# Hybrid decoder step: three banks for the within-block products, other positions for table turns and u products, ScalarE copies in the output projection

**Profiler page.** One profiled execution on the slowest core, in us unless ns is written; L12 is line 12 of the kernel. 1 busy time (PEld: TensorE's weight loads), 2 busy tenths in 40 slices (PEclk: granted clock), 3 DMA queues, 4 the chain that ended last, 5 costly groups with the idle time before them and its releaser, 6 DMA issues.

```text
span 1179.5 us, 18396 instructions; the slowest of 8 cores (1168.3 to 1179.5 us)
## 1 busy us (share of the span) xinstructions
PE 974.6 (83%) x6248; PEld 507.7 (43%) x6248; DVE 824.2 (70%) x1174; ACT 587.3 (50%) x1073; POOL 394.5 (33%) x342
## 2 busy tenths in 40 slices
PE   2768887366776777678788889999999999999997
PEld 1334444233333444334444445455555555444443
DVE  5868898778696787788847769886766766422322
ACT  3766567755456677767862234444444344211111
POOL 4424344157752534345300068980012210000000
PEclk9989998567987878978898989999999999999999
DMA  9575775157899989869546998996229992222231
GB/s 194 120 254 191 247 227 151 37 103 131 148 210 229 254 217 232 198 171 253 148 161 210 239 237 211 237 208 108 37 58 163 163 174 54 91 108 107 107 111 51
DMA packets 60633, 193.18 MB, mean 164 GB/s; under 512 B 9808, under 2 KB 19536, under 8 KB 51840
## 3 DMA queue, kind: packets, MB, share of 16 engines
q0 software_dynamic: 29520, 133.22, 51.4%
q1 hardware_dynamic: 31024, 58.80, 15.9%
HBM read 228.50 MB, written 25.42 MB: 215 GB/s over the span
## 4 chain that ended last, share of the span: by engine, by line
PE 53%; DVE 14%; DMA 12%; issue 9%; ACT 8%; POOL 3%; SPq 0%; ACTq 0%; DVEq 0%; another core or an unknown queue 0%; POOLq 0%
PE opx L2001 14%; PE opx L1908 8%; PE opx L1913 6%; PE optr L1913 6%; PE fpa L1908 4%; PE opx L1766 3%; DMA s_kt<-cache_k,s_idx 3%; PE psO L1395 3%; DMA wup<-w_up 3%; DVE s_kt L131 2%; DMA o_kp<-qkf 2%; PE pqk L309 2%; ACT eE L1445 2%; DVE l_sc L132 2%; PE pvu L323 1%
## 5 line engine op out<-in xcount | busy, mean ns | idle before, releaser
L1445 ACT ACTIVATE eE<-psS 128x1024 bf16<-128x1024 f32 (+3 forms) x160 | 141.4, 895 | 45.0 <-PE psS L1383 18.7
L2001 PE MATMUL opx<-wdb,mT 128*128 128x512 bf16 (+1 forms) x748 | 161.7, 379 | 1.7 <-DVE cbuf L1957 1.7
L1395 PE MATMUL psO<-vA,eE 128*128 128x129 bf16 x1088 | 107.8, 249 | 53.8 <-ACT eE L1445 50.4
L1395 PEld LDWEIGHTS psO<-vA,eE 128*128 128x128 bf16 x1088 | 79.3, 111 | 91.2 <-issue 89.8
L1908 PE MATMUL opx<-hn2T,wup 128*128 128x412 bf16 (+1 forms) x584 | 113.9, 337 | 1.1 <-DMA wup<-w_up 0.9
L2001 PEld LDWEIGHTS opx<-wdb,mT 128*128 128x128 bf16 (+1 forms) x748 | 72.5, 97 | 90.8 <-issue 2.5
L1927 ACT ACTIVATE cbuf<-opx,f_cvb,f_cvw 128x410 f32<-128x410 f32 (+1 forms) x73 | 50.5, 692 | 117.7 <-PE opx L1908 109.9
L1913 PE MATMUL opx<-hn2T,wup 128*128 128x410 bf16 (+1 forms) x448 | 86.9, 336 | 0.0
L2008 ACT ACTIVATE djunk<-dxt 128x1024 bf16<-128x1024 f32 (+1 forms) x17 | 18.0, 1057 | 137.7 <-DVE dxt L2016 137.7
L2016 DVE TENSOR_TENSOR dxt<-dxt,opx 128x1024 f32<-128x1024 f32 (+1 forms) x17 | 20.8, 1221 | 91.5 <-PE opx L2001 91.5
L1913 PE MATMUL optr<-hn2T,wup 128*128 128x410 bf16 (+1 forms) x432 | 83.8, 336 | 0.0
(11 more groups left out here) (346 smaller groups left out, 1916.3 us busy)
## 6 DMA issues: line engine op xcount, KB each, us to landing
wup<-w_up POOLq DMA_DIRECT2D x38, 512.0 KB
xt<-xp SPq DMA_DIRECT2D x16, 512.0 KB, 9.3
oxt<-xp SPq DMA_DIRECT2D x16, 512.0 KB, 5.8
xscr<-oxt SPq DMA_DIRECT2D x16, 512.0 KB, 8.7
dxt<-xscr SPq DMA_DIRECT2D x16, 512.0 KB, 3.3
o_yp<-dxt SPq DMA_DIRECT2D x16, 512.0 KB, 2.6
wdb<-w_down POOLq DMA_DIRECT2D x22, 256.0 KB, 12.7
winb<-w_in POOLq DMA_DIRECT2D x4, 1024.0 KB, 12.9
```

The lines of the kernel that those rows point to most:

```text
L1395: a = pe.matmul(accO(i), lhsT=eE[m % 2][:, c, qt * 128:(qt + 1) * 128], rhs=vA[:, kb, h, :], start=first, stop=(kb == 4 * QB + qt), skip_g ...
L1445: act.activation(out=eE[m % 2][:, :, qlo:512], in_=bank["qk", m, 0][:, :, qlo:512], func=AF.Exp, scale=0.125)._wait_ge(s_qk, 2 * m + 2).th ...
L2001: m = pe.matmul(px[i % 2][:n, hf, :], lhsT=mT[:, fc, c0:c0 + n], rhs=wdb[:, fc, hf * 512:(hf + 1) * 512], start=(fc == 0), stop=(fc == NFC ...
```

**Old kernel.**

| | us |
|---|---|
| median of 3 runs | 1185.94 |
| lowest, highest | 1185.94, 1280.84 |
| the profiled execution's own time | 1181.04 |
| its span on the slowest core | 1179.5 |

**Computes.**

```python
hn = rmsnorm(x, norm_mix)
proj = hn @ w_in                                  # 1024 -> q | k | v | u, 512 each
q, k = rope_partial(q, pos), rope_partial(k, pos)
o = rmsnorm(diff_attend(q, k, v), subln_g)        # samples: keys and values gathered by page_table
z, hT_re, hT_im = ssm_mixer(u, h0_re, h0_im, ...) # 32 groups of 16 channels, 64 complex states, D u, GELU, GLU
x = x + concat(o, z) @ w_o
h = rmsnorm(x, norm_ffn) @ w_up
x = x + (silu(conv3(h[:, :2816])) * h[:, 2816:]) @ w_down
y = rmsnorm(x, final_norm)
# outputs: y, k, v, the last SSM states, the last conv rows, for prompt and samples
```

**Modification.** In the entry stage the fourth weight block and the mask are asked for earlier, the load of the fifth position's x rows waits for the third weight block, later x rows are asked for one position later, the first query's way through DRAM follows the first stores at once, the first two key gathers wait for the fourth weight block, the key steps, powers and spreads stand at other positions, and the u products follow positions 4, 8, 12 and 16 instead of 6, 9, 12 and 16. In the scan stage the within-block products go over three PSUM banks instead of one, the first `act_last` comes between the copies, and the third and fourth tables are built at scans 4 and 8 instead of 2 and 6 (VectorE) and 5 and 9 instead of 4 and 8 (ScalarE). In the output projection the copy to hn2T moves from VectorE to ScalarE, and a key's multiplication and reduction stand two tiles apart.

```diff
--- before.py
+++ after.py
@@ -99,6 +99,14 @@
     g.dve.tensor_copy(out=f2(g.idx), in_=g.k_pff[:, 0:n])._wait_ge(o.h, o.n).then_inc(g.k_idx, 1)
 
 
+def sp_first_query(g, s_ks):
+
+    g.sp.wait_ge(s_ks, 1)
+    g.sp.dma_start(out=g.qscr, in_=g.qsf[:, :]).then_inc(g.k_qscr, 16)
+    g.sp.wait_ge(g.k_qscr, 16)
+    g.sp.dma_start(out=g.qb_early[:], in_=AP(g.qscr.tensor, 0, [[0, 128], [1, 512]])).then_inc(g.k_qb, 16)
+
+
 def pool_gather_k(g, T, bufs):
     n = len(bufs)
     if T >= n:
@@ -134,10 +142,9 @@
 
 ORDER_IN = [(SEQ, NSC)] + [(128 * i, 128) for i in range(16)]
 N_POWERS = 8
-KEYS_AT = [[]] * 4 + [[0], [1], [2, 3], [4], [5], [6, 7], [8], [9], [10, 11], [12], [13], [14], [15]]
-POWERS_AT = {2: (4,), 3: (5,), 4: (6,), 5: (7,)}
-SPREAD_AT = {2: (2,), 3: (3,), 4: (4, 5), 5: (6,), 6: (7,)}
-U_AT = {6: 0, 9: 1, 12: 2, 16: 3}
+KEYS_AT = [[]] * 4 + [[0, 1], [2], [3], [4], [5, 6], [7], [8], [9], [10, 11], [12], [13], [14], [15]]
+POWERS_AT = {2: (4, 5), 3: (6, 7)}
+SPREAD_AT = {3: (4, 5), 4: (6, 7)}
 
 
 def entry_stage(g):
@@ -194,11 +201,11 @@
         USE = {}
         for p in range(17):
             USE["v", p] = len(USE)
-            if p == 6:
+            if p == 4:
                 USE["us"] = len(USE)
-            if p in U_AT:
+            if p and p % 4 == 0:
                 for cu in range(4):
-                    USE["u", U_AT[p], cu] = len(USE)
+                    USE["u", p // 4 - 1, cu] = len(USE)
         hn = lambda p: hnB[(p - 1) // 4 % 2][:, :, (p - 1) % 4 * 128:(p - 1) % 4 * 128 + 128] if p else hnS[:]
         rows = lambda p: ORDER_IN[p][1]
 
@@ -217,20 +224,18 @@
             sp_x(2)
             sp.dma_start(out=bcq[:], in_=g.bcraw).then_inc(s_raw, 16)
             sp.dma_start(out=g.rope[:], in_=g.ropecs).then_inc(g.s_rope, 16)
-            sp_x(3), sp_x(4)
+            sp_x(3)
+            sp.wait_ge(s_w[2], 16)
+            sp_x(4)
             for p, (c0, n) in enumerate(ORDER_IN):
-                if p + 5 < 17:
-                    sp_x(p + 5)
+                if 1 <= p and p + 4 < 17:
+                    sp_x(p + 4)
                 sp.wait_ge(s_vu, USE["v", p] + 1)
                 sp.dma_start(out=g.o_vp[c0:c0 + n, :] if p else g.o_vs, in_=vf[p % 2][:n, :]).then_inc(s_vout[p % 2], 16)
                 sp.wait_ge(s_rope, 2 * p + 2)
                 sp.dma_start(out=g.o_kp[c0:c0 + n, :] if p else g.o_ks, in_=qkf[p % 2][:n, 1, :]).then_inc(s_kout[p % 2], 16)
                 if p == 0:
-                    sp.wait_ge(s_ks, 1)
-                    sp.dma_start(out=g.qscr, in_=g.qsf[:, :]).then_inc(g.k_qscr, 16)
-                elif p == 1:
-                    sp.wait_ge(g.k_qscr, 16)
-                    sp.dma_start(out=g.qb_early[:], in_=AP(g.qscr.tensor, 0, [[0, 128], [1, 512]])).then_inc(g.k_qb, 16)
+                    sp_first_query(g, s_ks)
             for j in range(2):
                 sp.wait_ge(s_vout[j], 16 * (9 - j))
                 sp.wait_ge(s_kout[j], 16 * (9 - j))
@@ -247,18 +252,19 @@
 
         def pool_all():
             g.own_pool.up(pool.memset(half[:], -0.5))
-            pool_w(0)
             pool.memset(bT[0:64, :, :, :, 16:32], 0.0)._wait_ge(g.own_pool.h, g.own_pool.n).then_inc(s_bz, 1)
             pool.wait_ge(s_gmx, 16)
-            pool_w(1)
-            pool.wait_ge(s_bz, 1)
+            pool_w(0), pool_w(1)
+            pool.memset(bT[64:128, :, :, :, 0:16], 0.0).then_inc(s_bz, 1)
+            pool.wait_ge(s_bz, 2)
             pool_root(0), pool_root(1)
-            pool.memset(bT[64:128, :, :, :, 0:16], 0.0)._wait_ge(s_r, 2).then_inc(s_bz, 1)
-            pool.memset(g.vA[:, :, :, 128:129], 1.0)._wait_ge(s_bz, 2)
+            pool.memset(g.vA[:, :, :, 128:129], 1.0)
             pool.wait_ge(s_w[0], 16)
             pool_w(2)
             pool_root(2)
             pool.wait_ge(s_w[1], 16)
+            pool_w(3)
+            pool.dma_start(out=g.negm[:], in_=g.trimask).then_inc(g.s_tri, 16)
             pool_root(3)
             pool.wait_ge(g.k_idx, 1)
             for p in range(17):
@@ -273,9 +279,7 @@
                 if 1 <= p and p + 3 < 17:
                     pool_root(p + 3)
                 if p == 1:
-                    pool_w(3)
-                    pool.dma_start(out=g.negm[:], in_=g.trimask).then_inc(g.s_tri, 16)
-                if p == 2:
+                    pool.wait_ge(s_w[3], 16)
                     pool_gather_k(g, 0, g.kt_early), pool_gather_k(g, 1, g.kt_early)
                 for T in KEYS_AT[p]:
                     if T + 2 < 16:
@@ -356,10 +360,10 @@
                     pe_turn_x(p + 1)
                 pe_qkv(p)
                 pe_turn_qk(p - 1)
-                if p == 6:
+                if p == 4:
                     pe_u_samples()
-                if p in U_AT:
-                    pe_u(U_AT[p])
+                if p % 4 == 0:
+                    pe_u(p // 4 - 1)
             pe_turn_qk(16)
 
         def act_square(p):
@@ -410,8 +414,8 @@
 
         def act_all():
             g.act_columns(0)
+            act_square(0), act_square(1)
             g.act_columns(1)
-            act_square(0), act_square(1)
             act_hn(0), act_hn(1)
             act_square(2)
             act_swapped()
@@ -426,10 +430,10 @@
             act_qkT(0)
             act_vf(1)
             act_qkb(1)
-            act_hn(3)
             act_square(4)
+            act_spread(2), act_spread(3)
             for p in range(2, 17):
-                if 2 < p < 16:
+                if p < 16:
                     act_hn(p + 1)
                 act_qkf(p)
                 act_vf(p)
@@ -439,11 +443,11 @@
                 act_qkb(p)
                 for k in SPREAD_AT.get(p, ()):
                     act_spread(k)
-                if p == 6:
+                if p == 4:
                     u = USE["us"]
                     act.activation(out=g.uS[:].rearrange("p a b -> p (a b)"), in_=pvu[u % 2][:, 0:16], func=AF.Copy)._wait_ge(s_pvu, u + 1).then_inc(s_vu, 1)
-                if p in U_AT:
-                    b = U_AT[p]
+                if p % 4 == 0:
+                    b = p // 4 - 1
                     if b == 0:
                         act.wait_ge(s_bTp, 2 * N_POWERS)
                     for cu in range(4):
@@ -686,6 +690,7 @@
         pT = [t_.bitcast(BF16)[:, :].rearrange("p (a b) -> p a b", b=128) for t_ in pTf]
         tA, w_ = (t_[:, :].rearrange("p (a b) -> p a b", b=256) for t_ in pTf)
         pkk = g.ps("pkk", [128, 2, 256], F32, st)
+        pk3 = [pkk, py[0][:, :].rearrange("p (a b) -> p a b", b=256), py[1][:, :].rearrange("p (a b) -> p a b", b=256)]
         pbs = pkk[:].rearrange("p a b -> p (a b)")[:, 0:32 * NSC].rearrange("p (c n s) -> p c n s", c=2, s=NSC)
         pgl = [pb[0][:].rearrange("p a b -> p (a b)"), pb[1][:].rearrange("p a b -> p (a b)"), pkk[:].rearrange("p a b -> p (a b)"), pTf[0][:, :], pTf[1][:, :], py[0][:, :], py[1][:, :]]
         vE = [at("z_v%d" % j, [128, 4, 512], BF16, g.low_at + 16416 + 4096 * j) for j in range(4)]
@@ -777,7 +782,9 @@
             act.wait_ge(s_wC, 16)
             act_skip(0), act_skip(1)
             for k in range(8):
-                act.activation(out=KK[:, 2 * k:2 * k + 2, :], in_=pkk[:], func=AF.Copy)._wait_ge(s_pkk, k + 1).then_inc(s_KK, 1)
+                if k == 6:
+                    act_last(0)
+                act.activation(out=KK[:, 2 * k:2 * k + 2, :], in_=pk3[k % 3][:], func=AF.Copy)._wait_ge(s_pkk, k + 1).then_inc(s_KK, 1)
         def act_skip(n):
             for k in range(2):
                 act.activation(out=dg[k][:, n, :], in_=g.idb[:, :], func=AF.Identity, scale=dhl[:, k, n:n + 1]).then_inc(s_dg, 1)
@@ -796,16 +803,16 @@
 
         def pe_within():
             pe.wait_ge(s_zero, 3)
-            pe.wait_ge(g.s_pso0, 2)
+            pe.wait_ge(g.s_pso0, 4)
             pe.wait_ge(s_wC0, 2)
             pe.wait_ge(s_wC, 16)
             for k in range(8):
-                if k:
-                    pe.wait_ge(s_KK, k)
+                if k >= 3:
+                    pe.wait_ge(s_KK, k - 2)
                 for p2 in range(2):
                     for ri in range(4):
                         for c in range(2):
-                            m = pe.matmul(pkk[32 * ri:32 * ri + 32, p2, 32 * ri:256], lhsT=bT[:, 2 * k + p2, c, 7, :], rhs=wC[:, 2 * k + p2, c, 0:8 - ri, :].rearrange("p a b -> p (a b)"),
+                            m = pe.matmul(pk3[k % 3][32 * ri:32 * ri + 32, p2, 32 * ri:256], lhsT=bT[:, 2 * k + p2, c, 7, :], rhs=wC[:, 2 * k + p2, c, 0:8 - ri, :].rearrange("p a b -> p (a b)"),
                                           start=(c == 0), stop=(c == 1), tile_position=(0, 32 * ri))
                 m.then_inc(s_pkk, 1)
 
@@ -858,8 +865,8 @@
             if n == 0:
                 dve.wait_ge(s_wB, 8)
                 dve.wait_ge(s_wCs, 8)
-            if n in (2, 6):
-                dve.wait_ge(s_fr, 2 + n // 4 + 1)
+            if n in (4, 8):
+                dve.wait_ge(s_fr, 2 + n // 4)
```

(43 more changed lines are left out.)

**Forecast.** Three stages, each limited by another thing, with TensorE bounding what follows the output projection: 6 + 7 + 8 = 21 us, of which 20 taken off, giving 1166 us, range 1155 to 1180.

**Outcome.** New time over old: 0.971, so faster.

| | before | after |
|---|---|---|
| median | 1185.94 us (1178.07 to 1280.84, 4 runs) | 1148.68 us (1145.25 to 1157.79, 4 runs) |
| span of the profiled execution, slowest core | 1179.5 us | 1149.1 us |
| ratio after to before | | 0.971, 95% interval 0.966 to 0.976 |

The kernel became faster by 2.9%, about 34 us. The ratio is of the fast runs alone, without the one of 1280.84 us, and so it gives 34 us where the two medians lie 37 us apart.

What follows compares the result with a forecast made beforehand.

Steps and rivals of the forecast that it cites:

- the entry stage: Entry: about half of the first keys' store of 17.59 us goes and VectorE gives some back, about 6 us saved.
- the scan stage: Scan: products over three banks and moved table turns, less what waits for gathered values take back, sum 7 us saved.
- the output projection: Output projection: taking the copy off VectorE and splitting key product and reduction removes most TensorE stalls, 8 us saved.
- the products: Scan: eight within-block products at TensorE's 1.08 us pace, from 8 x 1.84 to about 8 x 1.1, saving 5.5 us.
- the moved tables: Scan: no ScalarE wait at scan four, no VectorE need of the second table before scan two, 3 us less gather waits.
- The gathers: Scan: waits for gathered values, 10.29 us in the chain, take back part of the stage's gain.
- Attention: Attention: starts with gathers that keep their length, so 20 us is taken off instead of the sum of 21.

**Why the prediction fell short in the scan stage, and how it did elsewhere.**

The measured gain of about 34 us has four main parts: 8.2 us from the products over three banks, 7.4 to 8.2 us from the moved tables, 6.8 us in the entry stage, and 9.9 us in the output projection (11.6 less 1.7 given back at its end). Every part came out larger than its forecast. The main cause of the outcome, and of the miss, is the scan stage: 16.4 us where 7 were forecast. With the whole scan stage put back alone, its two stretches, from the last weight copy to the last scan, took 84.6 us instead of 68.5, and the kernel took 1163.37 us instead of 1148.68.

**The term that failed: the moved tables, 3 us less about 1.5.** The prediction named the mechanism, that VectorE would no longer need ScalarE's second table before scan 2, and priced it together with ScalarE's wait at scan 4 at 3 us. The waits of VectorE in the kernel before hold one of 12.8 us, in front of the third table. The chain of waits does not show it as a wait, for the chain runs through what VectorE waited for: the products and copies, then ScalarE's second table, then VectorE's third. Here is that piece of it, before (start us, length us, what; pieces under 0.6 us are left out):

```profile
237.28 0.60 ACT KK L780
238.86 0.96 ACT ets L831
239.84 1.07 ACT et L832
240.93 1.16 ACT etc L833
242.25 1.60 DVE et L823
243.87 0.70 DVE et L824
244.60 1.24 DVE et L825
245.93 0.70 DVE pT L863
```

The last copy ends at 237.88 us and scan 2 starts at 245.93 us: 8 us, in which ScalarE builds the second table and VectorE the third. That is what the move takes out of the way of scan 2. With the tables put back alone (VectorE's to scans 2 and 6, ScalarE's to 4 and 8), the kernel took 1160.5 us, and the stretch from the last copy to the last scan took 69.1 us instead of 61.7.

Where the scans start shows that nothing else in the loop became shorter (us, medians over the eight cores, starts of instructions):

| kernel | last copy to scan 2 | scan 1 to scan 2 | scan 2 to scan 15 |
|---|---|---|---|
| before | 8.7 | 19.9 | 61.2 |
| tables put back | 8.6 | 11.4 | 60.6 |
| only VectorE's tables put back | 8.5 | 11.6 | 63.6 |
| one bank put back | 0.9 | 12.2 | 61.7 |
| whole scan stage put back | 8.7 | 19.9 | 60.9 |
| after | 0.5 | 3.5 | 61.1 |

The whole 16.4 us lie between scan 1 and scan 2, about 8 from each edit. The third table costs VectorE its time at scan 4 as well (5.3 us in the kernel after), but there the loop absorbs it: from scan 2 on it is as long as before. VectorE had room in it, busy 45.0 to 45.9 us of 54 on each core before (246 to 300 us). It is a move of work, not a removal, and it pays because ahead of scan 2 it stood in the way of all later scans, and at scan 4 it does not lengthen the loop.

**The products: 5.5 us forecast, 8.2 measured.** The mechanism was right: the copy and the next product alternated. The forecast's own figures, 8 x 1.84 down to 8 x 1.1, make 5.9 and not 5.5. The rest of the size was off by two things, the rate of a stream and a rise of TensorE's clock. The forecast took 1.08 us per product, which is what a round of 16 matmuls costs when it begins and ends alone. In the stream the products, and so the copies, follow each other every 0.85 us at the same granted clock of 0.50, as here (start us, us, what), in the kernel after:

```profile
216.14 0.60 ACT L787 ACTIVATE KK<-py 128x512 bf16<-128x512 f32 x1 [0.26 <-PE py L815]
216.99 0.60 ACT L787 ACTIVATE KK<-pkk 128x512 bf16<-128x512 f32 x1 [0.26 <-PE pkk L815]
217.84 0.60 ACT L787 ACTIVATE KK<-py 128x512 bf16<-128x512 f32 x1 [0.26 <-PE py L815]
```

Then the granted clock rose, to 0.98 from 218.8 us on, the products were done sooner, and ScalarE set the pace at 0.5 to 0.6 us for the last two copies; on the other seven cores this began earlier, for the last three to five. With 0.85 us to the end the last copy would have come 7.8 us after the last weight copy and not 6.8 (an estimate: 2.2 us to the first copy, 0.5 to the second, then 6 x 0.85). So the stream's rate explains about 1.3 of the 2.3 us between 5.9 and 8.2, and the rise of the clock about 1. The Trainium skill ("TensorE: Matmul & The Clock Gate", "Step-by-step: what each phase is for") says that the drain of one matmul overlaps the fill of the next, so that an isolated matmul costs more than one in a stream. This trace agrees, 0.85 us against 1.08. The three banks themselves are what the Trainium skill ("PSUM — Partial Sum Buffer", "Summary: rules for kernel authors") advises for reading PSUM while matmuls run: a different bank. Here that was worth 8.2 us, and with one bank put back alone the stretch was 15.0 us again.

**The gathers took nothing back.** The prediction took off about 1.5 us because the chain of before held a 10.29 us wait for gathered values. With one bank put back alone GpSimd again asked for its gathers some 8 us late, and the stretch from the last copy to the last scan was still 62.6 us long, 0.9 more than after. In this loop the gathers had slack; a long piece of the chain is not a cost that stays when the pieces around it move.

**The entry stage: 6 us forecast, 6.8 measured, and neither reason borne out.** What the prediction said would go did go: ScalarE's wait for a slow store of keys, 7.5 to 8.8 us on every core. The gain shows at that place. The store of keys at the fourth position (medians over the cores) was issued at 56.9 us before and 56.5 after, the one at the fifth at 72.3 and 65.6. But the prediction took the slow store for that of the first keys; it belongs to the third position. It gave two reasons why the wait would go. The first was that no load would stand ahead of the store: ahead of the third position's store one still stands. The second was that the fourth weight block would be asked for earlier: with that block asked for late again, alone, the stage ended at 184.9 us, the same as a kernel with the new entry stage run beside it. So this term came close by luck, as far as its reasons go. Which edit removes the wait is open.

**The output projection: 8 us forecast, 11.6 less 1.7 measured.** The mechanism held: a key product and its reduction, with the copy to hn2T, were more than VectorE's free time per tile. With this stage put back alone, first to last matmul went from 62.4 to 73.5 us. After, all tiles follow at 3.45 + 0.45 us, so the stall goes wholly, and with it the slow tiles behind it. The forecast had kept some of the stall. How much of it the copy and how much the split brings was not tried.

**Attention: nothing that can be told.** The prediction took off 1 us for gathers there. Attention took 260.0 us before and 260.9 after, and from 258.8 to 261.4 us in kernels that share it, so neither a loss nor its absence is shown. The up projection at 324.0 and 323.1 us shows that the stages behind passed the gain on.

**What to carry to other kernels.**

When an edit moves a wait in an in-order program, ask for the waits of each engine in that stretch, not for the chain alone: here the chain hid an idle piece of 12.8 us on VectorE. Then measure along the chain from the last work that stays to the first useful work behind the wait (8 us here), for that is what the move returned, although the work itself was only moved. Look whether the engine has idle time at the new place. A producer and a consumer that alternate over one PSUM bank paid both and two handovers in each round here (1.84 us); price the new pace by a stream (0.85 us), not by a lone round (1.08 us). A forecast that comes close by its number says nothing for its reasons: the entry stage's were not borne out.

**What the runs showed of the hardware that was not expected.**

TensorE's granted clock rose while the products ran as a stream, and stayed at the lower level while they alternated with the copies. These are stretches of before and then of after, each on one core: from and to, us, then busy time and instructions of TensorE, its weight loads, VectorE, ScalarE and GpSimd, then granted clock, DMA share and GB/s.

```profile
226.00:238.00 12.00, 7.04 (x103) 4.00 (x102) 3.32 (x6) 4.30 (x9) 0.00 (x0) 0.50 0.00 0
```

```profile
213.00:216.00 3.00, 2.67 (x60) 2.49 (x62) 2.96 (x2) 2.50 (x7) 2.11 (x2) 0.50 0.03 8
216.00:220.00 4.00, 4.00 (x80) 2.81 (x71) 3.50 (x7) 3.09 (x7) 0.00 (x0) 0.65 0.00 0
220.00:228.00 8.00, 5.44 (x65) 3.81 (x66) 7.59 (x16) 7.88 (x17) 6.71 (x7) 1.00 0.60 97
```

Before, TensorE was busy 7.04 of 12 us and stayed at 0.50 (1.2 GHz). After, it was busy nearly without a gap from 213.3 us on, stood at 0.50 until 218.5 us, went to full clock (2.4 GHz) inside the stretch of 0.65, and was at 1.00 afterwards. The same shows in the output projection, in the stretches around the two stalls of before:

```profile
627.00:635.00 8.00, 4.58 (x30) 2.26 (x28) 7.86 (x7) 1.45 (x3) 0.00 (x0) 0.93 0.45 146
635.00:642.00 7.00, 7.00 (x32) 3.17 (x30) 2.92 (x5) 1.44 (x3) 0.00 (x0) 0.59 0.69 223
655.00:661.00 6.00, 2.58 (x16) 1.14 (x15) 5.86 (x7) 1.45 (x3) 0.00 (x0) 1.00 1.02 172
661.00:667.00 6.00, 6.00 (x32) 2.71 (x30) 3.04 (x5) 1.44 (x3) 0.00 (x0) 0.72 1.02 184
```

After each stall TensorE is wholly busy, but at a mean clock of 0.59 and 0.72, and the tile's sixteen matmuls take 5.95 and 5.10 us instead of 3.45. So about 4.2 us of the 11.6 that the stage gained (2.50 and 1.65 us, on this core) are the slower clock behind the two stalls, not the stalls themselves.
